# First feed-forward of the prompt cores: another order of the work on VectorE, ScalarE and GpSimd

**Trace summary.** How to read it: one execution, slowest core, us unless ns; L and a number is a source line. 1 busy time by engine, 2 the same in 40 slices (tenths; PEclk the granted TensorE clock), 3 DMA queues, 4 the chain that set the end, 5 groups by cost and what they waited for, 6 DMA issues and landing times.

```text
span 1354.8 us, 21949 instructions; the slowest of 8 cores (1087.0 to 1354.8 us)
## 1 busy us (share of the span) xinstructions
PE 1224.1 (90%) x8532; PEld 1120.7 (83%) x8532; DVE 833.8 (62%) x1362; ACT 482.9 (36%) x834; POOL 569.9 (42%) x425
## 2 busy tenths in 40 slices
PE   4799999999996898899899998699989899999997
PEld 3688888888884887888788888699987788999997
DVE  4756566656668467665665656876623877665443
ACT  3533333333334433434343323232425666502001
POOL 3656566656666586864566644200003333001000
PEclk6799999999998899999999999799999899999999
DMA  5323233333321322232222216566322112698980
GB/s 136 93 80 102 91 102 102 102 96 102 101 93 32 116 86 80 94 93 79 77 94 94 94 60 195 167 188 204 109 90 82 47 63 94 202 325 253 293 265 17
DMA packets 49729, 162.39 MB, mean 120 GB/s; under 512 B 6992, under 2 KB 9424, under 8 KB 49616
## 3 DMA queue, kind: packets, MB, share of 16 engines
q1 hardware_dynamic: 46176, 158.40, 37.7%
q10 hardware_dynamic: 3440, 2.48, 0.6%
HBM read 159.17 MB, written 1.70 MB: 119 GB/s over the span
## 4 chain that ended last, share of the span: by engine, by line
PE 75%; DVE 10%; issue 5%; POOL 4%; ACT 3%; DMA 1%; SPq 0%; DVEq 0%; ACTq 0%; POOLq 0%
PE ps L2605 30%; PE ps L2622 13%; PE ps L3512 8%; PE ps L3055 7%; PE ps L3041 6%; PE ps L3029 5%; PE ps L3641 3%; DVE low L2489 2%; DVE first_x L2697 1%; DMA raw<-in_w_tiles 1%; PE ps L3579 1%; DVE xop_low L2567 1%; POOL wb_low L2996 1%; ACT gh L2682 1%; DVE taps_l L3123 1%
## 5 line engine op out<-in xcount | busy, mean ns | idle before, releaser
L2605 PE MATMUL ps<-xop_high,high 128*128 128x256 f32 x1232 | 355.6, 289 | 37.6 <-DVE low L2489 24.8
L2605 PE MATMUL ps<-xop_low,high 128*128 128x256 f32 x1232 | 353.0, 287 | 0.0
L2605 PE MATMUL ps<-xop_high,low 128*128 128x256 f32 x1232 | 352.9, 286 | 0.0
L2605 PEld LDWEIGHTS ps<-xop_high,high 128*128 128x128 f32 x1232 | 241.0, 196 | 41.6 <-DVE low L2489 22.5
L2605 PEld LDWEIGHTS ps<-xop_low,high 128*128 128x128 f32 x1232 | 241.1, 196 | 1.2 <-issue 0.5
L2605 PEld LDWEIGHTS ps<-xop_high,low 128*128 128x128 f32 x1232 | 240.8, 195 | 0.0
L2489 POOL TENSOR_TENSOR low<-raw,high 128x512 fp32r<-128x512 f32 x88 | 121.7, 1404 | 275.0 <-ACT high L2480 275.0
L2489 DVE TENSOR_TENSOR low<-raw,high 128x512 fp32r<-128x512 f32 x220 | 194.9, 903 | 17.8 <-ACT high L2480 8.2
L2480 ACT CAST high<-raw 128x512 fp32r<-128x512 f32 x308 | 169.2, 618 | 92.9 <-POOL raw L2463 76.8
L2622 PE MATMUL ps<-gh,dhigh 128*128 128x512 f32 x352 | 150.6, 428 | 56.4 <-DVE first_x L2697 26.1
L2622 PE MATMUL ps<-gl,dhigh 128*128 128x512 f32 x352 | 145.0, 412 | 0.0
(11 more groups left out here) (228 smaller groups left out, 2256.6 us busy)
## 6 DMA issues: line engine op xcount, KB each, us to landing
raw<-in_w_tiles SPq DMA_DIRECT2D x86, 512.0 KB, 4.4
draw<-in_w_tiles SPq DMA_DIRECT2D x44, 512.0 KB, 4.8
tail_k<-in_w_tiles SPq DMA_DIRECT2D x40, 512.0 KB, 5.9
wb_raw<-in_w_tiles SPq DMA_DIRECT2D x31, 512.0 KB, 5.0
tail_b<-in_w_tiles SPq DMA_DIRECT2D x30, 512.0 KB, 5.8
wc_raw<-in_w_tiles SPq DMA_DIRECT2D x23, 512.0 KB, 4.5
tail_c<-in_w_tiles SPq DMA_DIRECT2D x20, 512.0 KB, 5.8
wa_raw<-in_w_tiles SPq DMA_DIRECT2D x18, 512.0 KB, 5.2
```

The costliest lines, as they stand in the source:

```text
L2605: mm = pe.matmul(product_region(J, p), w(J, UNIT_OF[p])[:, rows], x[:, p, kb, :], start=(p in (0, 2, 3) and kb == 0 and k == 0), stop=(kb ...
```

**Timings so far.**

- time, median of 3 runs: 1358.66 us (1354.19 to 1448.63)
- profiled execution: its own time: 1356.82 us
- its span, slowest core (7): 1354.8 us
- spans of cores 0 to 3 / 4 to 7: 1087.0 to 1098.5 us / 1350.3 to 1354.8 us
- granted TensorE clock, cores 0 to 3 / 4 to 7: 0.908 to 0.913 / 0.956 to 0.965
- busy on core 7: PE, DVE, ACT, POOL: 1224.1, 833.8, 482.9, 569.9 us
- busy in 200 to 440 us (pass one): PE, DVE, ACT, POOL: 215.06, 156.88, 87.44, 149.46 us
- granted clock in 200 to 440 us, 500 to 860 us: 0.98, 0.97
- PE L2605 (up products) / L2622 (down products), by the chain's share of the span: 30% / 13%

**Task.**

```
layer: x <- LN1(alpha*x + 0.5*SwiGLU_1(x))
       ... input projection, stick-breaking attention, conv module, mix, LN2 ...
       x <- LN3(alpha*x + 0.5*SwiGLU_2(x))

def swiglu_half(x, w_up, w_down):
    gate, up = jnp.split(jnp.einsum('btd,df->btf', x, w_up), 2, axis=-1)
    return jnp.einsum('btf,fd->btd', jax.nn.silu(gate) * up, w_down)
```

**Modification.** VectorE: in the odd tile it makes the low weights of the even tile as before, grouped a little differently; in the even tile it now makes low parts 0, 1 and 2 of the next odd tile between the combining steps; while the down products run it does adds alone, and low parts 3 and 4 follow the last add. The centring and scaling of pass one's norm, which stood whole after a group, go in four pairs into an even tile. At the boundary of the passes six of the fourteen token low parts stay between the adds; the other eight follow them, mixed with the combining steps. ScalarE casts every tile's weights one tile earlier than it did for even tiles, in the order 0, 4, 5, 3, 1, 2, 6, and casts the down weights first in the odd tile. GpSimd does the low down weights first and then sums and low parts of the next two tiles. The tokens of pass two wait for the product that last reads each operand instead of for the whole last tile of pass one. In the next stage one low tile moves a step earlier.

```diff
--- before.py
+++ after.py
@@ -2407,6 +2407,7 @@
         def late_program():
 
             X_BANK = [0, 3]
+            HIGH_ORDER = (0, 4, 5, 3, 1, 2, 6)
             KEY_BLOCKS = 2 * GROUP // P
 
             def raw_unit(J, pos):
@@ -2481,7 +2482,7 @@
 
             def low_weights(eng, J, p):
 
-                eng.wait_ge(L["w_high"], 7 * J + p + 1)
+                eng.wait_ge(L["w_high"], 7 * J + (HIGH_ORDER.index(p) if J else p) + 1)
                 if p in (0, 1, 4):
                     eng.wait_ge(L["w_sum"], 4 * J + {0: 3, 1: 4, 4: 4}[p])
                 elif p in (3, 5):
@@ -2513,15 +2514,15 @@
                 for kb in range(4 * k + 2 * c, 4 * k + 2 * c + 2):
                     eng.wait_ge(S[f"xa_in{kb}"], 16 * (t + 1))
 
-            def x_free(eng, t):
+            def x_free(eng, t, p):
                 if t:
-                    eng.wait_ge(L["up_used"], 7 * FT)
+                    eng.wait_ge(L["up_used"], 7 * (FT - 1) + p + 1)
 
             def tokens_dve(dve, t, c):
 
                 x_landed(dve, t, 0, c)
                 x_landed(dve, t, 1, c)
-                x_free(dve, t)
+                x_free(dve, t, 3)
                 dve.tensor_tensor(xop_raw[:, 3, PAIRS[c], :], corner(t, 0, T1, c), corner(t, 0, T0, c), ALU.subtract) \
                     .then_inc(L["t_dve"], 1)
                 dve.wait_ge(L["t_dve"], 4 * t + 2 * c + 1)
@@ -2532,9 +2533,10 @@
 
                 x_landed(pool, t, 0, c)
                 x_landed(pool, t, 1, c)
-                x_free(pool, t)
+                x_free(pool, t, 2)
                 pool.tensor_tensor(xop_raw[:, 2, PAIRS[c], :], corner(t, 1, T1, c), corner(t, 0, T1, c), ALU.subtract) \
                     .then_inc(L["t_pool"], 1)
+                x_free(pool, t, 5)
                 pool.wait_ge(L["t_dve"], 4 * t + 2 * c + 2)
                 pool.tensor_tensor(xop_raw[:, 5, PAIRS[c], :], corner(t, 1, T0, c), xop_raw[:, 1, PAIRS[c], :], ALU.subtract) \
                     .then_inc(L["t_pool"], 1)
@@ -2546,7 +2548,7 @@
                 if p in PLAIN:
                     k, cols = PLAIN[p]
                     x_landed(act, t, k, c)
-                    x_free(act, t)
+                    x_free(act, t, p)
                     x = corner(t, k, cols, c)
                 else:
                     if p in (1, 3):
@@ -2717,12 +2719,12 @@
                 act.wait_ge(L["l_mean"], 1)
                 act.copy(lnr[:, :], ps[:, bank, :]).then_inc(L["l_moved"], 1)
 
-            def norm_centre(dve, t, mean):
+            def norm_centre(dve, t, mean, some=range(KB)):
                 if t:
                     dve.wait_ge(L["l_mean"], 2)
                 else:
                     dve.wait_ge(L["l_moved"], 1)
-                for kb in range(KB):
+                for kb in some:
                     dve.wait_ge(L["acc"], KB * (FG * (t + 1) - 1) + kb + 1)
                     dve.tensor_tensor(acc(t)[:, kb, :], acc(t)[:, kb, :], mean, ALU.subtract).then_inc(L["l_cent"], 1)
 
@@ -2758,10 +2760,10 @@
                 act.wait_ge(L["l_cent"], KB * (t + 1))
                 act.activation(lnr[:, :], lns[:, :], ACT.Exp, scale=-0.5).then_inc(L["l_rstd"], 1)
 
-            def norm_scale(dve, t):
+            def norm_scale(dve, t, some=range(KB)):
                 dve.wait_ge(L["l_rstd"], t + 1)
                 dve.wait_ge(L["const_in"], 16 * len(SHARED_CONSTS))
-                for kb in range(KB):
+                for kb in some:
                     dve.wait_ge(L["l_cent"], KB * t + kb + 1)
                     dve.scalar_tensor_tensor(out=acc(t)[:, kb, :], in0=acc(t)[:, kb, :], scalar=lnp[:, 0, kb:kb + 1],
                                              in1=lnr[:, :], op0=ALU.mult, op1=ALU.mult).then_inc(L["l_scaled"], 1)
@@ -2789,38 +2791,67 @@
                             pe.wait_ge(L["acc"], KB * (G + 1))
                             norm_var(pe, 0, 6)
 
-            def group_up_dve(dve, J, follower):
-
-                low_some(dve, follower, (0,))
+            def low_some(dve, J, *products):
+                if J < 2 * FT:
+                    for p in products:
+                        low_weights(dve, J, p)
+
+            def norm_step(dve, G, n):
+                if G == FG + 2:
+                    norm_centre(dve, 0, lnr[:, :], range(2 * n, 2 * n + 2))
+                elif G == FG + 6:
+                    norm_scale(dve, 0, range(2 * n, 2 * n + 2))
+
+            def odd_up_dve(dve, J):
+
+                low_some(dve, J + 1, 0, 1)
                 combine(dve, J, 0)
-                low_some(dve, follower, (1,))
+                low_some(dve, J + 1, 2)
                 combine(dve, J, 1)
-                low_some(dve, follower, (2,))
+                low_some(dve, J + 1, 3)
                 combine(dve, J, 2)
-                low_some(dve, follower, (3, 4))
+                low_some(dve, J + 1, 4)
                 combine(dve, J, 3)
                 hidden(dve, J, 0)
                 combine(dve, J, 4)
                 hidden(dve, J, 1)
                 hidden_low(dve, J)
 
-            def low_some(dve, J, products):
-                if J is not None:
-                    for p in products:
-                        low_weights(dve, J, p)
+            def even_up_dve(dve, J, G):
+
+                combine(dve, J, 0)
+                norm_step(dve, G, 0)
+                combine(dve, J, 1)
+                norm_step(dve, G, 1)
+                combine(dve, J, 2)
+                norm_step(dve, G, 2)
+                low_some(dve, J + 1, 0)
+                combine(dve, J, 3)
+                hidden(dve, J, 0)
+                norm_step(dve, G, 3)
+                low_some(dve, J + 1, 1, 2)
+                combine(dve, J, 4)
+                hidden(dve, J, 1)
+                hidden_low(dve, J)
 
             def high_some(act, J, products):
-                if J is not None:
+                if J < 2 * FT:
                     for p in products:
                         high_weights(act, J, p)
 
-            def group_up_act(act, J, follower, downs=()):
-
-                high_some(act, follower, range(5))
+            def odd_up_act(act, J, G):
+
+                high_down(act, G, 0)
+                high_down(act, G, 1)
                 silu_act(act, J, 0)
-                high_some(act, follower, range(5, 7))
-                for G, k in downs:
-                    high_down(act, G, k)
+                silu_act(act, J, 1)
+                hidden_high(act, J)
+
+            def even_up_act(act, J):
+
+                high_some(act, J + 1, HIGH_ORDER[:5])
+                silu_act(act, J, 0)
+                high_some(act, J + 1, HIGH_ORDER[5:])
                 silu_act(act, J, 1)
                 hidden_high(act, J)
 
@@ -2832,28 +2863,30 @@
                     for c in range(2):
                         tokens_high(act, 0, p, c)
                     high_weights(act, 0, p)
-                group_up_act(act, 0, 1)
+                even_up_act(act, 0)
                 scale_tokens(act, 0)
+                high_some(act, 2, HIGH_ORDER)
                 for t in range(2):
                     for g in range(FG):
                         G, J = FG * t + g, FT * t + 2 * g + 1
-                        group_up_act(act, J, J + 1 if J + 1 < 2 * FT else None, ((G, 0), (G, 1)))
+                        odd_up_act(act, J, G)
                         if 2 * g + 2 < FT:
-                            group_up_act(act, J + 1, None)
-                            high_some(act, J + 2, range(7))
+                            even_up_act(act, J + 1)
+                            high_some(act, J + 3, HIGH_ORDER)
                         elif t == 0:
                             for p in range(7):
                                 for c in range(2):
                                     tokens_high(act, 1, p, c)
-                            group_up_act(act, FT, FT + 1)
+                            even_up_act(act, FT)
                             scale_tokens(act, 1)
+                            high_some(act, FT + 2, HIGH_ORDER)
                         if G == FG + 1:
                             keep_mean(act, 6)
                         elif G == FG + 2:
                             norm_squares(act, 0)
                         elif G == FG + 4:
                             norm_rstd(act, 0, 6)
-                        elif G == FG + 6:
+                        elif G == FG + 7:
                             norm_shift(act)
 
             def forward_dve(dve):
@@ -2872,36 +2905,46 @@
                     elif p == 6:
                         combine(dve, 0, 3)
                 hidden(dve, 0, 0)
-                low_some(dve, 1, (0, 1, 2))
+                low_some(dve, 1, 0, 1, 2)
                 combine(dve, 0, 4)
-                low_some(dve, 1, (3, 4))
+                low_some(dve, 1, 3, 4)
                 hidden(dve, 0, 1)
                 hidden_low(dve, 0)
                 for t in range(2):
                     for g in range(FG):
```

(56 more changed lines are left out.)

**Predicted.** TensorE was taken to bound the stage, losing time to waits for adds; gains of 15 (groups) + 7 (boundary) + 4 (norm) + 3 (low down weights) - 2 = 27 us, from 1357, gave 1330 us, range 1314 to 1348.

**After the run.** Slower: a run takes 3.3% more time than it did.

The changed kernel took 1401.75 us (median; 1399.07 to 1403.44, 4 runs), against 1357.14 us for the kernel before in the same comparison: a ratio of 1.0334, 95% interval 1.0304 to 1.0365. It is slower by over 2%; the forecast was 1330 us, range 1314 to 1348.

What follows compares the result with a forecast made beforehand.

Steps and rivals of the forecast that it cites:

- What bounds the stage: Up and down products: TensorE bounds the stage, and loses time there waiting for VectorE's adds, 26.1 and 19.8 us in all.
- that step, and the whole chain to the first add, moves back by 1.28 - 0.48 = 0.8 us: Even tile's last combining step: two low weights (1.28 us) placed directly ahead, where VectorE idles 0.48 us, delay it 0.8 us.
- should have gained 0.5: First add of a group: 1.28 us of low weights leave ahead of it, its chain starts 0.8 us later; gain about 0.5.
- one way to the other side: Even tile: next odd tile's weight sums land after VectorE reaches them, 1.5 us lost in some 20 groups, about 1375 us.
- the later, shorter wait that vanished: Later, shorter waits for adds in a group vanish, an estimated 0.2 to 0.3 us.
- The norm steps: Centring and scaling no longer stand whole ahead of combining steps: about 4 us gained for both.
- Boundary of the passes: Adds held by VectorE there: eight of fourteen token low parts leave, at 0.89 us each, gaining 7 us.
- 3 us for low down weights that come earlier: GpSimd's earlier low down weights may save 3 us where they were late.
- The 2 us set against it: Loss for low part 1 of pass two's first tiles, which stands ahead of their combining and needs the last weight sum.

**Why the prediction was wrong.**

**Main cause of the outcome.** The changed kernel took 1401.75 us against 1357.14 because VectorE instructions that read two SBUF tensors were placed ahead of the last combining step of the even tile, where GpSimd, which reads SBUF too, works beside it. Two low weights directly ahead of that step last 2.62 us instead of 1.28. With the low part ahead of them, late and also stretched, they bring the step 3.4 us late in a typical group of pass one. TensorE, which waits for the first add behind that step, stands still 4.0 us there (2.7 to 4.8 us in the other groups, 9.14 us in the two that also centre and scale the norm) and then runs some 3 us at the lower clock. With nothing changed but a wait that keeps GpSimd still until the step is done, the kernel took 1347.79 us, 0.9877 of the kernel before. The Trainium skill, "SBUF — State Buffer", in the section on the two separate sides, says that a VectorE instruction with two SBUF inputs and a GpSimd instruction that reads SBUF share one pair of ports and block each other for a whole instruction; the traces agree: a low weight takes 0.69 us alone and up to 1.82 beside GpSimd, while adds with one input in PSUM stay at 0.68 to 0.69 in the mean in every kernel.

**What bounds the stage: right.** TensorE waits for VectorE's adds, and what stands ahead of the first add decides. With all low weights placed behind the first two adds the kernel took 1328.83 us.

**The step that failed: "that step, and the whole chain to the first add, moves back by 1.28 - 0.48 = 0.8 us".** The position was read rightly, and the idle time; the 1.28 us was the price of two low weights at a place where GpSimd rested. At the new place they cost 2.62 us, which adds 1.3 us. The profile page before held the warning: the mean of one low weight on VectorE was 903 ns, where one alone takes 690. Low part 0 was put at nothing. It waited 2.22 us for the weight sum and then ran 1.70 us, so the combining step behind it began 20.15 us after the pair of up tiles did, against 18.75 us in the kernel before; that adds some 1.3 us more. Together the last step is 3.4 us late instead of 0.8, so the first add lost about 2.1 us where it should have gained 0.5.

The forecast had named one way to the other side, weight sums that land after VectorE reaches them, at 1.5 us a group. That came true: together with the stretch of low part 0 itself, from 0.69 to 1.70 us, it makes the 1.3 us just named, about half of what the forecast missed at this step. With low part 0 kept in the even tile and 1 and 2 taken out, the kernel took 1334.47 us, since the delay then falls mostly into idle time. No run took out low part 0 alone.

**Left out: the clock.** The forecast counted waits alone. In a typical group of pass one, a wait of 4.0 us was followed by 4.7 us at a granted clock of 0.64, and 36 matmuls took 10.07 us instead of 8.45. The Trainium skill, "TensorE: Matmul & The Clock Gate", Part 1, describes two levels, 1.2 and 2.4 GHz, chosen by how busy the engine has been; the rows agree, with stretches at 0.50 and at 1.00. The kernel before already fell to the lower clock in nine of 20 groups, after a wait of 1.9 us; the changed kernel did in 18 of 20. In that typical group the gap between pairs of up tiles went from 13.65 to 16.8 us: the wait is 2.1 us of that and the clock 1.6, less 0.6 for the later, shorter wait that vanished (with it 36 matmuls had taken 9.04 us at full clock). In the whole span waits for adds grew by 35.2 us and TensorE's busy time by 16.6.

**The norm steps: wrong in sign.** For not standing whole ahead of the combining steps they were to gain about 4 us. In the kernel before, centring and scaling held TensorE for 1.07 and 1.54 us in its up products. In the even tile, between combining steps and beside GpSimd, eight centring steps took 12.3 us instead of 4.9, and in the two groups concerned TensorE waited 9.14 us for the first add, against 2.7 to 3.3 us in the other groups of that pass. That is some 12 us of loss, read from the trace; no run moves the norm steps alone. Every kernel tried keeps them there: even with all low weights behind the first two adds, these two groups waited 5.39 and 5.26 us where their neighbours waited 0.7.

**Left out: GpSimd's side of the change.** With VectorE's low weights put back between the adds and all else kept, the kernel took 1376.94 us, still 1.05% above the kernel before. In most groups GpSimd's earlier sums now ran beside the two low weights ahead of the first add (2.38 us). Holding those sums back until the two are done brought 1353.81 us, 0.34% below the kernel before.

**Boundary of the passes: about right, for two reasons together.** A gain of 7 us was forecast for fewer token low parts, and 3 us for low down weights that come earlier. From the last up product before the boundary to the next one, the time went from 27.0 us (408.4 to 435.45) to 18.9 us (439.3 to 458.2), 8 us. Of this, 3.7 us are the wait for low down weights, 6.6 us before and 2.9 now, and only some 4.5 us are the adds. The 2 us set against it, for the low weights of the first tiles of pass two, came as 1.4 us (a wait of 4.98 us became 6.42).

**How it adds up.** By TensorE's timeline, the gaps between pairs of up tiles grew by 32.5 us in the ten groups of pass one, by 9.6 us in eight groups of pass two, and by 15.3 us in the two with the norm steps, 57 us together. The boundary, the start and the later stages gave about 10 us back, which leaves the 46.8 us by which the span grew.

**What to carry to other kernels.**

Price an instruction at the place where it will stand, by rows of the same kind that have the same company on the other engines: here a VectorE instruction with two SBUF inputs cost up to 2.6 times its time alone beside GpSimd work. Then ask what lies between the last producer and the first consumer of the bounding engine, and keep that stretch free of work that can wait and of a GpSimd that can wait. Count a loss of clock as well when waits grow; it need not come in every group, so look at many. Moving work out of one tight place (ahead of the adds) into another (ahead of the step that feeds them) gained nothing; here the places with slack were between the later adds.

**What the runs showed of the hardware.**

- VectorE's 128x512 float32 subtraction from two SBUF tensors took 0.69 us (two in a row 1.28) with GpSimd idle, and up to 1.82 us where it began beside a GpSimd one (two in a row 2.38 to 3.41); its 128x512 add with one PSUM input had a mean of 679 to 686 ns in all seven kernels.
- The stretch is mutual: two GpSimd low weights took 2.51 us alone and 3.45 us beside VectorE's.
- A wait of about 1.9 us ahead of the same 36 matmuls was followed by 8.45 to 9.05 us from the first to the last of them in eleven groups of the kernel before, and by over 10.3 us in nine.
- A single added wait on an engine that is 42% busy changed the time by 4.6% of the kernel before (ratio 1.0334 to 0.9877).
